# Two extra columns carry the norm's shift through the first pair of matmuls

**Profiler page.** How to read it: one execution, slowest core, us unless ns; L and a number is a source line. 1 busy time by engine, 2 the same in 40 slices (tenths; PEclk the granted TensorE clock), 3 DMA queues, 4 the chain that set the end, 5 groups by cost and what they waited for, 6 DMA issues and landing times.

```text
span 2039.2 us, 29287 instructions
## 1 busy us (share of the span) xinstructions
PE 1989.3 (98%) x10542; PEld 1630.0 (80%) x10542; DVE 763.9 (37%) x1276; ACT 655.0 (32%) x1031; POOL 1005.8 (49%) x835
## 2 busy tenths in 40 slices
PE   6999999999999999999999999999999899999998
PEld 4777777787667888778877887788788777999998
DVE  4222122357761214523122353221233775564213
ACT  4211111243443223412212242122123444444433
POOL 2444444443213444445544454454445433977987
PEclk9999999999999999999999999999999899999999
DMA  9555655343112333553453236534523422655664
GB/s 336 173 185 175 205 188 167 113 113 105 42 42 72 103 93 93 163 177 115 122 165 118 84 99 208 170 92 141 181 65 109 136 78 58 184 165 145 185 177 133
DMA packets 413575, 279.25 MB, mean 137 GB/s; under 512 B 25346, under 2 KB 398588, under 8 KB 406060
## 3 DMA queue, kind: packets, MB, share of 16 engines
q1 hardware_dynamic: 401868, 206.79, 34.3%
q10 hardware_dynamic: 11520, 71.05, 9.5%
q0 software_dynamic: 96, 0.16, 0.0%
HBM read 276.92 MB, written 1.05 MB: 136 GB/s over the span
## 4 chain that ended last, share of the span: by engine, by line
PE 84%; POOL 5%; issue 4%; DVE 3%; DMA 2%; SPq 1%; ACT 0%; ACTq 0%; POOLq 0%; DVEq 0%
PE bank L1237 26%; PE bank L1238 25%; PE bank L1239 25%; POOL w_lo L463 5%; PE bank L1346 3%; DVE u_lo L904 1%; PE bank L1600 1%; PE bank L1582 1%; DMA dft_tok<-in_c_dft_tok 1%; PE bank L1535 1%; SPq L368 1%; DMA mod_first<-in_mod_w 1%; DVE tmp L891 1%; PE bank L1482 1%; SPq L372 0%
## 5 line engine op out<-in xcount | busy, mean ns | idle before, releaser
L463 POOL TENSOR_TENSOR w_lo<-w_raw,w_hi 128x512 fp32r<-128x512 f32 (+2 forms) x824 | 1003.2, 1247 | 1022.1 <-ACT w_hi L495 1021.6
L1237 PE MATMUL bank<-u_hi,w_hi 128*128 128x512 f32 (+1 forms) x2016 | 738.0, 366 | 12.4 <-DVE u_lo L904 9.1
L1238 PE MATMUL bank<-u_lo,w_hi 128*128 128x512 f32 (+1 forms) x2016 | 726.9, 361 | 0.0
L1239 PE MATMUL bank<-u_hi,w_lo 128*128 128x512 f32 (+1 forms) x2016 | 726.3, 360 | 0.0
L1237 PEld LDWEIGHTS bank<-u_hi,w_hi 128*128 128x128 f32 x2016 | 386.8, 192 | 94.9 <-DVE hf L960 21.0
L495 ACT ACTIVATE w_hi<-w_raw 128x1024 fp32r<-128x1024 f32 (+2 forms) x412 | 385.7, 968 | 177.5 <-PE bank L1239 161.7
L1238 PEld LDWEIGHTS bank<-u_lo,w_hi 128*128 128x128 f32 x2016 | 386.8, 192 | 55.8 <-issue 1.7
L1239 PEld LDWEIGHTS bank<-u_hi,w_lo 128*128 128x128 f32 x2016 | 386.1, 191 | 56.6
L960 DVE TENSOR_TENSOR hf<-bank,sg 128x512 f32<-128x512 f32 (+1 forms) x85 | 53.2, 625 | 628.4 <-ACT sg L593 628.4
L1237 PE MATMUL bank<-h_hi,w_hi 128*128 128x512 f32 (+1 forms) x704 | 256.0, 364 | 0.0
L1238 PE MATMUL bank<-h_lo,w_hi 128*128 128x512 f32 (+1 forms) x704 | 255.4, 363 | 0.0
(11 more groups left out here) (155 smaller groups left out, 1491.0 us busy)
## 6 DMA issues: line engine op xcount, KB each, us to landing
w_raw<-in_ffn_w_in SPq DMA_DIRECT2D x176, 512.0 KB, 3.8
mod_w<-in_mod_w ACTq DMA_DIRECT2D x56, 1024.0 KB, 7.0
w_raw<-in_w_in SPq DMA_DIRECT2D x68, 512.0 KB, 3.7
w_raw<-in_ffn_w_out SPq DMA_DIRECT2D x64, 384.0 KB, 3.4
w_raw<-in_ffn_w_out SPq DMA_DIRECT2D x64, 320.0 KB, 3.2
mod_first<-in_mod_w SPq DMA_DIRECT2D x4, 2048.0 KB, 14.7
mod_w<-in_mod_w ACTq DMA_DIRECT2D x16, 512.0 KB, 5.4
w_raw<-in_w_o SPq DMA_DIRECT2D x16, 512.0 KB, 4.2
```

The costliest lines, as they stand in the source:

```text
L463: pool.tensor_tensor(w_lo[:, slot, k0:k1, :], w_raw[:, slot, k0:k1, :], w_hi[:, slot, k0:k1, :].bitcast(F32), ALU.subtract).then_inc(S("w_ ...
L1237: pe.matmul(dst, w_hi[:, slot, kk, :], hi_[:, ka, 0:n], start=start, stop=False)
L1238: pe.matmul(dst, w_hi[:, slot, kk, :], lo_[:, ka, 0:n], start=False, stop=False)
L1239: return pe.matmul(dst, w_lo[:, slot, kk, :], hi_[:, ka, 0:n], start=False, stop=stop)
```

**Starting point.**

| what | us |
|---|---|
| median of three runs (range) | 2039.94 (2037.84 to 2040.84) |
| the profiled execution: time, span | 2040.97, 2039.2 |
| TensorE (PE) busy | 1989.3 (98%) |
| VectorE (DVE), ScalarE (ACT), GpSimd (POOL) busy | 763.9, 655.0, 1005.8 |
| mean granted TensorE clock | 0.988 |
| PE waits for u_lo of the norm (L904) | 9.1, in 4 times |
| PE waits for the Fourier tables (dft_tok) | 2.3, in 2 times |
| matmuls of L1275 and L1276, 80 each, busy | 18.9 and 19.4 |

**Task.**

```python
def modulate(u, shift, scale):
    return u * (1 + scale) + shift
...
    for l in range(DEPTH):
...
        x = x + 0.5 * mx[2] * swiglu(modulate(rms_norm(x, norm_ffn1[l]), mx[0], mx[1]), ffn1_w_in[l], ffn1_w_out[l])
...
        ux = modulate(rms_norm(x, norm_mix[l]), mx[3], mx[4])
        uh = modulate(rms_norm(h, norm_mix[l]), mh[3], mh[4])
        yx, yh = token_mixer(ux, uh, w_in[l], ...)
        x = x + mx[5] * yx
        x = x + 0.5 * mx[8] * swiglu(modulate(rms_norm(x, norm_ffn2[l]), mx[6], mx[7]), ffn2_w_in[l], ffn2_w_out[l])
```

**Modification.** The two-column shift (rounded and remainder) is written into a 272-wide tile behind the 256 columns of the unnormalised latent stream, so matmuls of 258 columns give the product and the shift's product together. The context half goes to a bank of its own in matmuls of 256 columns. The separate shift matmuls are gone. For 512-token norms the latent half of the first operand now lies in other tiles than `u_hi`, `u_lo`. Mean and spread move to other chunks, two weight conversions of ScalarE move behind the norm (one of them for 256 tokens), the Fourier tables are loaded ahead of the mixer's norm, and TensorE's third pair of units in the feed-forward part waits for the two scalings rather than the product.

```diff
-    MEAN_AT = {TOK: 2, SEQ: 4}
-    SPREAD_AT = {TOK: 5, SEQ: None}
+    MEAN_AT = {2 * TOK: 1, TOK + SEQ: 2, 2 * SEQ: 1}
+    SPREAD_AT = {2 * TOK: 3, TOK + SEQ: 4, 2 * SEQ: 4}
+
+    def first_bank(k):
+
+        l, w = divmod(k, 3)
+        return 0 if w == 1 else 2 * (ffn_step(l, (1, 0, 2)[w], 0) % 2)
+
+    def first_x(k):
+
+        if norm_tokens(k) == SEQ:
+            return u_hi, u_lo
+        return (first_hi_m, first_lo_m) if k % 3 == 2 else (first_hi_f, first_lo_f)
+
+    def first_operand(k, v, cols=slice(0, SEQ)):
+
+        if v:
+            return u_hi[:, :, SEQ:TOK], u_lo[:, :, SEQ:TOK]
+        return tuple(a[:, :, cols] for a in first_x(k))
+
+    def first_half(k, u, v):
+
+        return bank[:, first_bank(k) + u, 0:SEQ] if v == 0 else bank[:, 6 + u, 0:SEQ]
...
-                if k and d in (DC - 3, DC - 1):
-                    q = 4 + (d == DC - 1)
-                    hi(ph, q % ph.nu, q // ph.nu)
                 q = DC * k + d
-                if k:
-                    act.wait_ge(S("first_used"), DC * (k - 1) + d + 1)
                 act.wait_ge(S("t_ready"), q + 1)
                 for v in range(n // SEQ):
+                    if k and SEQ * v + SEQ == n:
+                        if d < DC - 1:
+                            act.wait_ge(S("first_used"), (DC - 1) * (k - 1) + d + 1)
+                        else:
+                            act.wait_ge(S("w_used"), finished(ph, 1 % ph.nu, 1 // ph.nu))
                     cols = slice(SEQ * v, SEQ * v + SEQ)
                     last = act.activation(u_hi[:, d, cols], tmp[:, d % 3, cols], ACT.Identity, bias=colB[:, k, v, d:d + 1])
                 last.then_inc(S("u_hi_done"), 1)
-                if k and d == DC - 1:
-                    act.wait_ge(S("rstd_spread"), k + 1)
-                    act.activation(rstd[:, 0:n], bank[:, 5, 0:n], ACT.Copy).then_inc(S("rstd_copied"), 1)
+                if k and n == SEQ and d == DC - 3:
+                    hi(ph, 4 % ph.nu, 4 // ph.nu)
+            if k:
+                act.wait_ge(S("rstd_spread"), k + 1)
+                act.activation(rstd[:, 0:n], bank[:, 5, 0:n], ACT.Copy).then_inc(S("rstd_copied"), 1)
+                for q in (4, 5) if n == TOK else (5,):
+                    hi(ph, q % ph.nu, q // ph.nu)
...
-                for s, d, nn in zip(slots, dsts, n):
-                    last = three(d, s, kk, u_hi, u_lo, kk, nn, kk == 0, kk == DC - 1)
-                    if kk == DC - 1 and not early:
+                for u, (s, d, nn) in enumerate(zip(slots, dsts, n)):
+                    ends = kk == 0, kk == DC - 1
+                    if not early:
+                        last = three(bank[:, d, 0:nn], s, kk, u_hi, u_lo, kk, nn, *ends)
+                    else:
+                        xh, xl = first_operand(k, 0, slice(0, SEQ + 2))
+                        last = three_of(bank[:, d, 0:SEQ + 2], s, kk, xh[:, kk], xl[:, kk], *ends)
+                        if nn == TOK:
+                            ch, cl = first_operand(k, 1)
+                            last = three_of(bank[:, 6 + u, 0:SEQ], s, kk, ch[:, kk], cl[:, kk], *ends)
+                    if kk == DC - 1:
                         last.then_inc(S("w_used"), 1)
                 if early:
-                    last.then_inc(S("first_used"), 1)
-                    if kk == MEAN_AT[n[0]]:
+                    if kk < DC - 1:
+                        last.then_inc(S("first_used"), 1)
+                    if kk == MEAN_AT[sum(n)]:
                         mean_square(k)
-                    if kk == SPREAD_AT[n[0]]:
-                        spread(k)
-            if early:
-                for u, s in enumerate(slots):
-                    shift = bank[:, 6 + u, 0:4]
-                    for kk in range(DC):
-                        pe.matmul(shift, w_hi[:, s, kk, :], shift_split[:, kk, :], start=kk == 0, stop=False)
-                        last = pe.matmul(shift, w_lo[:, s, kk, :], shift_split[:, kk, :], start=False, stop=kk == DC - 1)
-                    last.then_inc(S("w_used"), 1)
-                    if u == 0 and SPREAD_AT[n[0]] is None:
+                    if kk == SPREAD_AT[sum(n)]:
                         spread(k)
...
-                    wait(pe, S("h_prod"), s0 + s - 1)
+                    if k and half == 0 and isinstance(s, int) and s == 2:
+                        pe.wait_ge(S("gate_scaled"), 2 * l + f - 1)
+                        pe.wait_ge(S("up_scaled"), 2 * l + f - 1)
+                    else:
+                        wait(pe, S("h_prod"), s0 + s - 1)
```

More of the change, by code:

```diff
@@ L60 @@
 LO_SPLIT = 4
+U_GAP = 16
 V_MODB, V_N1, V_NM, V_N2, V_FIN, V_C, V_CC, V_QN, V_KN, V_ROWS = 0, 72, 80, 88, 96, 104, 112, 120, 121, 122
@@ L189, in build @@
         z0.append(z0[-1] + (TT if l == DEPTH - 1 else 2 * TT))
-    vec_rows = sb("vec_rows", [V_ROWS, DEPTH, P])
     band = sb("band", [P, GRID_W])
     head_mean = sb("head_mean", [P, P])
-    shift_split = sb("shift_split", [P, DC, 4], F32R)
+    sb("pad_x", [P, 32])
     x = sb("x", [P, DC, TOK])
@@ L233, in build @@
         hf = place(st, "hf", [P, 2, TOK])
+        place(st, "pad_first", [P, DC * U_GAP])
         mod_w = place(st, "mod_w", [P, 2, WIDE])
+    with ExitStack() as st:
+        place(st, "pad_hidden", [P, 2 * FH * TOK])
+        first_hi_f = place(st, "first_hi_f", [P, DC, SEQ + U_GAP], F32R)
+        place(st, "pad_mod", [P, 2 * WIDE + DC * U_GAP])
+        first_lo_f = place(st, "first_lo_f", [P, DC, SEQ + U_GAP], F32R)
+    with ExitStack() as st:
+        first_hi_m = place(st, "first_hi_m", [P, DC, SEQ + U_GAP], F32R)
+        first_lo_m = place(st, "first_lo_m", [P, DC, SEQ + U_GAP], F32R)
     with ExitStack() as st:
@@ L237, in build @@
         mod_first = place(st, "mod_first", [P, N_START, DC, MG])
+        vec_rows = place(st, "vec_rows", [V_ROWS, DEPTH, P])
     with ExitStack() as st:
@@ L251, in build @@
             with ExitStack() as st3:
+                dft_tok = place(st3, "dft_tok", [P, 2, TT, SEQ])
+                dft_chan = place(st3, "dft_chan", [P, 2 * P])
                 fT = place(st3, "fT", [P, 2, TOK])
                 Zs = place(st3, "Zs", [P, 2, 4, 2 * P])
-                dft_chan = place(st3, "dft_chan", [P, 2 * P])
-                dft_tok = place(st3, "dft_tok", [P, 2, TT, SEQ])
         with ExitStack() as st2:
@@ L516, in first_scaled @@
                 cols = slice(SEQ * v, SEQ * v + SEQ)
-                last = act.activation(u_hi[:, bass.ds(m + i * 2, 1), cols].rearrange("p a n -> p (a n)"),
+                last = act.activation(first_operand(k, v)[0][:, bass.ds(m + i * 2, 1)].rearrange("p a n -> p (a n)"),
                                       x[:, bass.ds(m + i * 2, 1), cols].rearrange("p a n -> p (a n)"),
@@ L660, in _ @@
             ffn(l, 1)
+            wait(act, S("o_ready"), job0[l] // 2)
+            act.wait_ge(S("mod_mm"), 2 * BG_BASE[l, 1] + 2 * BG_COUNT[l, 1])
+            act.dma_start(dft_chan[:], t["c_dft_chan"]).then_inc(S("dft_loaded"), 16)
+            act.dma_start(dft_tok[:], t["c_dft_tok"]).then_inc(S("dft_loaded"), 16)
             norm(norm_of(l, 0), (l, "head"))
@@ L666, in _ @@
             act.dma_start(bias[:], t["na_bias"][l]).then_inc(S("bias_loaded"), 16)
-            act.dma_start(dft_chan[:], t["c_dft_chan"]).then_inc(S("dft_loaded"), 16)
-            act.dma_start(dft_tok[:], t["c_dft_tok"]).then_inc(S("dft_loaded"), 16)
             def square_head(c):
@@ L844, in columns_norm @@
                 shift = colB[:, k].rearrange("p v d -> p d v")
-                link(dve.tensor_copy(shift_split[:, :, 0:2], shift))
-                dve.tensor_tensor(shift_split[:, :, 2:4], shift, shift_split[:, :, 0:2].bitcast(F32), ALU.subtract)\
+                shift_hi, shift_lo = first_operand(k, 0, slice(SEQ, SEQ + 2))
+                link(dve.tensor_copy(shift_hi, shift))
+                dve.tensor_tensor(shift_lo, shift, shift_hi.bitcast(F32), ALU.subtract)\
                    .then_inc(S("shift_ready"), 1)
@@ L865, in first_split @@
             for v in range(norm_tokens(k) // SEQ):
-                xs, hs, ls = (a[:, bass.ds(m + i * 2, 1), SEQ * v:SEQ * v + SEQ].rearrange("p a n -> p (a n)") for a in (x, u_hi, u_lo))
+                xs = x[:, bass.ds(m + i * 2, 1), SEQ * v:SEQ * v + SEQ].rearrange("p a n -> p (a n)")
+                hs, ls = (a[:, bass.ds(m + i * 2, 1)].rearrange("p a n -> p (a n)") for a in first_operand(k, v))
                 last = dve.scalar_tensor_tensor(out=ls, in0=xs, scalar=colA[:, k, v, bass.ds(m + i * 2, 1)], in1=hs.bitcast(F32),
@@ L911, in norm @@
                 dve.wait_ge(S("rstd_copied"), k)
[L912 to L915, removed]
+                ph = phase_of(k)
+                dve.wait_ge(S("w_used"), finished(ph, 1 % ph.nu, 1 // ph.nu))
+                b = first_bank(k)
+                link(dve.tensor_copy(shift_sum[:], bank[:, b:b + 2, SEQ:SEQ + 2]))
         def mod_extract(G, layer, group):
@@ L974, in first_hidden @@
```

(28 more changed lines are left out.)

**Predicted.** TensorE was taken as the bound (98% busy), VectorE's normalisation close behind. Gains of 22 us at five norms and up to 2.3 us from Fourier tables, less about 3 us for late conversions, gave 2019 us, between 2011 and 2028.

**Outcome.** Run time went down by 0.93%.

The changed kernel takes 2022.44 us (median of four runs, 2021.84 to 2025.24) against 2040.39 us for the kernel before on the same chip: a ratio of 0.9907 on record, with a 95% interval of 0.9891 to 0.9923 (the two medians alone give 0.9912). The profiled span went from 2039.2 to 2020.2 us, 19.0 us less, and the mean granted clock from 0.988 to 0.996.

What follows compares the result with a forecast made beforehand.

Steps and rivals of the forecast that it cites:

- The shift matmuls and the low clock behind them, 5.2 us a place: At each of five norms, removing 32 narrow matmuls frees TensorE of 3.7 us plus about 1.5 us of half clock.
- Columns of 258 and 256 cost 0.014 us a pair more, 2.4 us in all: In the first pair, each 512-column matmul becomes 258 plus 256; 168 split pairs cost TensorE 2.4 us in all.
- VectorE's normalisation starts 2.4 us and ends 4 to 5 us sooner: Spread moves from chunk 5 to 3, 2.4 us sooner; without conversions inside, GpSimd's stretching, about 1.3 us twice, should go.
- 4.5 us at norms 1 to 3, 3.5 us at the fourth, 5 us at the fifth: Gain counted at each of the five norms, 22 us in all; at the fourth VectorE stays the bound.
- the forecast's net 21 us: Whole kernel: 22 us gained at five norms, up to 2.3 us from Fourier tables, about 3 us lost to late conversions.
- Fourier tables, up to 2.3 us: Loading the Fourier tables before the norm saves up to 2.3 us of waiting.
- Late conversions and their collisions, about 3 us: Behind the normalisation, ScalarE's moved weight conversions may come late and collide with the following evictions, costing about 3 us.
- Slower if 258 columns go at the pace of 512: First pair: 240 matmuls at 0.11 us more cost 26 us, so the kernel takes 2044 us; chance of slower 0.02.

**Why the prediction was right, and what it missed.**

The change takes the shift's matmuls off TensorE by adding two columns to the first pair. It also makes the norm's statistics earlier, moves two weight conversions of ScalarE behind the norm, and lets TensorE's third pair wait for less. The kernel went from 2040.39 to 2022.44 us (ratio 0.9907); forecast were 2019 us, between 2011 and 2028.

**Main cause.** TensorE was freed of narrow matmuls, and two other waits were kept from taking the gain back. Between two pairs of weight units it lost, at five places, 3.5 to 5.1 us of narrow matmuls and 1.7 or 3.4 us of half clock. With those matmuls left out of the old kernel and nothing put in their place (the shift's product is then missing), the time fell by only 3 us (ratio 0.9983), and TensorE's waits for the normalised operand rose from 9.1 to 24.5 us. With the new order of mean, spread and conversions alone it fell by about 6 us (0.9971). With both it was no better (0.9968), because TensorE then waited 3.8 us at each of norms 2 and 3 for the product of the first pair, whose banks it needed. With that wait relaxed too, the old kernel reached 2023.10 us, ratio 0.9906: all of the change's gain, without its 258 columns, its new tiles or its early tables.

Of the new order it is mean and spread that count. With these put back to their old places the changed kernel took 2032.19 us (0.9957), so half of the gain stayed and half went; with the two conversions put back it took 2024.72 us (0.9912), as good as all of it.

Point by point:

- *The shift matmuls and the low clock behind them, 5.2 us a place.* TensorE is busy 27.1 us less in the changed kernel; with the 2.4 us that the forecast gives the split that makes 29.5 us, 5.9 us a place. The narrow matmuls took 3.7, 3.5, 3.9, 3.7 and 5.1 us at the five norms. At norms 3 and 5 the clock fell while they ran (at norm 3 they went from 1212.66 to 1216.59 us), and the low clock cost 3.4 us and not 1.5 (granted clock 0.66 over the 10 us around them). That it came with them is shown: with them left out and nothing else changed, the granted clock behind the first pair of norms 1 to 3 was 1.00.
- *Columns of 258 and 256 cost 0.014 us a pair more, 2.4 us in all.* Measured 0.55 us for the first pair of norm 1, where 48 pairs made 0.67 us. Right.
- *VectorE's normalisation starts 2.4 us and ends 4 to 5 us sooner.* Measured 2.3 and 4.4 us at norm 1. Right, and the earlier start is worth half of the gain.
- *4.5 us at norms 1 to 3, 3.5 us at the fourth, 5 us at the fifth.* Measured 2.8, 4.8, 6.3, 1.2 and 4.1 us. The sum, 19.2 us, is near the forecast's net 21 us, but its shares are not: the two mixer norms (1 and 4) gave 4 us where 8 were forecast. Part of the agreement is luck of the clock, which lost 1.7 us more at norm 3 than at norm 2 in the one trace of the kernel before.
- *Fourier tables, up to 2.3 us.* The wait of 2.3 us is gone from the trace, but no run shows that loading them early did it. It is gone as well in the kernel before with the new order alone, which issues the load at its old place in the program: at norm 1 it goes out at 455.7 instead of 458.9 us and lands in 6.0 us instead of 8.6.
- *Late conversions and their collisions, about 3 us.* This term was mis-sized, and it hid the step that failed. In the mixer the waits of the head statistics and the swap went from 0.6 and 0.5 us to 4.1 and 3.2 us, 6 us more. In the feed-forward part the late conversions would have cost far more, 12.0 us by the pair of kernels that differ in the wait alone (2035.12 and 2023.10 us). The forecast counted the relaxed wait for nothing, though it was in the diff; by these numbers it kept the forecast's 3 us from becoming some 15, an estimate. So the total was right while one of its conditions was not seen.
- *Slower if 258 columns go at the pace of 512.* Ruled out: 431.77 to 431.89 us, 0.12 us.

Moving the conversions back inside the norm cost the changed kernel nothing that can be measured: they stretch VectorE wherever they stand. The traces also show how much the relaxed wait matters in each case. At norm 2 of the changed kernel TensorE starts the third pair, and VectorE makes the product that the old wait asked for, at

```profile
838.16 0.39 PE L1286 MATMUL bank<-u_hi,w_hi 128*128 128x512 f32 x1
```

```profile
839.17 2.33 DVE L1023 SCALAR_TENSOR_TENSOR hf<-hf,shift_sum,sg 128x256 f32<-128x256 f32 x2 [2.27 <-ACT sg L635]
```

The product ends at 841.50 us, so the old wait would have held TensorE for 3.3 us. With the conversions inside the norm the two stand at 840.86 and 841.51 us, 0.65 us apart. By this estimate the relaxed wait mostly undoes what the late conversions bring, and they bring no time of their own. Not run is the changed kernel with the old wait put back, with the conversions at either place.

**What to carry to other kernels.**

Where two engines run side by side towards the same matmul, shortening one only turns its time into waiting; read from the trace when the other would be ready before counting a gain. When work is moved behind a stage, follow every consumer of that engine's next result, and let each wait ask only for what it needs, here that a bank has been read and not that the product of its content is done. A small correction that needs the same weights as a large matmul can ride in it as extra columns: here that cost 0.55 us at a norm instead of 3.7 us. And when a change has several parts, try each one's removal from the changed kernel: here the late conversions were worth nothing, and they made one other part necessary.

**What the hardware showed that was not expected.**

GpSimd's subtraction stretches some VectorE instructions and not others. The trace of the changed kernel, two lines of VectorE that work side by side with it at the mixer norms (min, median and max in ns):

```profile
L1103 DVE TENSOR_SCALAR qk<-qk,shift_sum x7: 582/1145/1377, 454.1 to 1596.2; 128x256 f32<-128x256 f32 x7
```

```profile
L1099 DVE TENSOR_TENSOR qk<-bank,rstd x7: 406/412/424, 453.3 to 1595.8; 128x256 f32<-128x256 f32 x7
```

The same addition took 353 ns (median) in the kernel before, and 0.62 us for two at norm 1 of the changed kernel with its conversions back inside the norm, where GpSimd does not subtract beside it; there the last four u_lo are stretched instead (2.95 us). The addition reads and writes SBUF alone; the multiplication that reads PSUM keeps its 412 ns. The Trainium skill, GPSIMD Engine Reference, "1. Specifications", says that GpSimd's SBUF interface is shared with VectorE and contended by VectorE instructions in a two-port mode or with two SBUF inputs. By that rule the addition is exposed, as "VectorE: DVE Perf Modes" in the Trainium skill, "Mode 2×_2P", gives float32 tensor_scalar on SBUF both ports. The two rows agree.

TensorE's clock after the same pause was not the same from kernel to kernel. At norm 5 TensorE waits 2.0 to 2.1 us for GpSimd in every kernel; the 3.6 us behind that wait, in the kernel before and in the changed one:

```profile
1829.90:1833.50 3.60, 3.59 (x17) 3.60 (x18) 1.47 (x2) 1.18 (x1) 1.19 (x1) 0.53 0.68 197
```

```profile
1815.00:1818.60 3.60, 3.60 (x30) 3.60 (x31) 2.04 (x4) 2.70 (x4) 1.42 (x2) 1.00 0.70 200
```

The granted clock is 0.53, nearly the lower level of 1.2 GHz, in one and 1.00, 2.4 GHz, in the other: 17 matmuls against 30. It was 0.53 to 0.58 in three more variants of the old kernel, the one with three parts (2023.10 us) among them, and 1.00 in the old kernel with only its narrow matmuls left out. The changed kernel had 1.00 with early conversions too, but 0.53 with late mean and spread. So it follows no part of the change, and some 1.7 us of norm 5's 4.1 us ((1.00 - 0.53) x 3.6 us) are this and not the change. The Trainium skill, TensorE: Matmul & The Clock Gate, "What's actually happening", says that the number of slow matmuls at a kernel's start varies from run to run of one kernel. Each of these traces is of another kernel, but that the clock varies within one is shown: over 20 runs of the kernel before, the mean granted clock went from 0.985 (2048.54 us) to 0.991 (2037.56 us).
